# Hybrid decoder layer on 8 cores: the second norm's rows turned to feature order by DMA, not by TensorE

### What does this kernel compute?

```python
def rms_norm(x, g):
    xf = x.astype(jnp.float32)
    y = xf * lax.rsqrt(jnp.mean(xf * xf, axis=-1, keepdims=True) + RMS_EPS)
    return (y * g.astype(jnp.float32)).astype(x.dtype)

def hybrid_layer(h, ...):
    u = rms_norm(h, norm_mix_g)
    z = u @ w_in
    ...                                     # pooling branch y_pool, attention branch y_attn
    merged = jax.nn.sigmoid(z_gp) * y_pool + jax.nn.sigmoid(z_ga) * y_attn
    h = h + merged @ w_out                  # D_MODEL = 1024

    u2 = rms_norm(h, norm_mlp_g)            # the second norm
    h = h + jnp.square(jax.nn.relu(u2 @ w_up)) @ w_down      # D_FF = 4096
    return h
...
    h = rms_norm(h, norm_final_g)
```

### What does the change do?

For tile 0 nothing is changed. For tiles 1 to 7 ScalarE issues, for each block of 128 rows, one transposing DMA of 128 x 1024 bf16 from `ub` straight into `uT2`, one block behind its own norm work. TensorE's transposes of these tiles are gone. VectorE's multiplication by the gain waits for the DMA and works in place on `uT2`; the reuse of a `ub` buffer waits for the DMA that read it. ScalarE's norm work of the next tile begins once the last matmuls of up have ended.

```diff
@@ semaphores
+        d_T2 = [S("d_T2a"), S("d_T2b")]
@@ TensorE
                 for d in range(4):
                     for b in range(TB):
                         dn_group(t, d, b)
-                        if d == 1 and t + 1 < nt:
-                            transposes2(t + 1, b)
@@ ScalarE
+            def turn(t, b):
+
+                n = TB * t + b
+                e.wait_ge(v_u2, n + 1)
+                e.dma_start(out=uT2[:, :, b * 128:(b + 1) * 128], in_=ub[:, n % 2, :], transpose=True).then_inc(d_T2[n % 2], 16)
+
...
                 if t + 1 < nt:
+                    e.wait_ge(p_up, 32 * (t + 1))
                     for b in range(TB):
                         norm2(t + 1, b)
+                        if b > 0:
+                            turn(t + 1, b - 1)
+                    turn(t + 1, TB - 1)
@@ VectorE, u2_rows
-                if n >= 2:
+                if n >= TB + 2:
+                    e.wait_ge(d_T2[n % 2], 16 * ((n - TB) // 2))
+                elif n >= 2:
                     e.wait_ge(p_T2, n - 1)
@@ VectorE, uT2_copy
-                e.wait_ge(p_T2, n + 1)
-                e.tensor_tensor(out=uT2[:, :, b * 128:(b + 1) * 128], in0=bankT(4 + b), in1=g_mlp,
-                                op=ALU.mult).then_inc(v_uT2, 1)
+                rows = uT2[:, :, b * 128:(b + 1) * 128]
+                if t == 0:
+                    e.wait_ge(p_T2, n + 1)
+                    e.tensor_tensor(out=rows, in0=bankT(4 + b), in1=g_mlp, op=ALU.mult).then_inc(v_uT2, 1)
+                else:
+                    e.wait_ge(d_T2[n % 2], 16 * ((n - TB) // 2 + 1))
+                    e.tensor_tensor(out=rows, in0=rows, in1=g_mlp, op=ALU.mult).then_inc(v_uT2, 1)
```

### What does the profiler show before the change?

The page is one execution under the profiler, slowest core; times in us unless marked ns, Lnnn a source line. Parts: engine busy times, 40 slices in busy tenths (PEclk is TensorE's granted clock), DMA queues, the critical chain, the costliest instruction groups (busy, mean ns, idle before and its releaser), DMA issues.

```text
span 1930.1 us, 27613 instructions; the slowest of 8 cores (1925.9 to 1930.1 us)
## 1 busy us (share of the span) xinstructions
PE 1883.9 (98%) x9882; PEld 856.7 (44%) x9882; DVE 646.4 (33%) x959; ACT 615.6 (32%) x1034; POOL 440.1 (23%) x416
## 2 busy tenths in 40 slices
PE   5999999999999999999999999999999999999998
PEld 2534444444444434444444444444444444444443
DVE  4264624526254473231232142042142132123202
ACT  2554654555555433213112211310410311311221
POOL 1343224041300002403302401600610520330240
PEclk9999999999999999999999999999999999999999
DMA  9947558485562576565545646646737556553451
GB/s 176 228 96 184 92 128 151 93 194 92 128 175 88 191 246 211 213 221 195 218 171 204 236 157 236 233 160 218 253 140 250 199 193 219 186 218 131 161 188 44
DMA packets 45700, 343.42 MB, mean 178 GB/s; under 512 B 4352, under 2 KB 4480, under 8 KB 25856
## 3 DMA queue, kind: packets, MB, share of 16 engines
q1 hardware_dynamic: 36480, 306.81, 45.2%
q0 software_dynamic: 9088, 34.83, 12.1%
HBM read 321.93 MB, written 75.50 MB: 206 GB/s over the span
## 4 chain that ended last, share of the span: by engine, by line
PE 91%; DVE 3%; DMA 2%; issue 1%; ACT 1%; POOL 1%; DVEq 0%; SPq 0%; ACTq 0%; POOLq 0%
PE ps L284 52%; PE ps L507 23%; PE ps L317 5%; PE ps L471 5%; PE ps L416 2%; PE ps L378 1%; DMA XZ<-xT_own 1%; PE ps L408 1%; PE ps L481 1%; DMA wA<-w_in 1%; DMA G<-xT_pro 1%; DVE UTT L818 1%; POOL ub L1133 0%; DVE gfin_sb L867 0%; DVE QO L872 0%
## 5 line engine op out<-in xcount | busy, mean ns | idle before, releaser
L284 PE MATMUL ps<-UTT,wA 128*128 128x512 bf16 x3776 | 831.7, 379 | 0.4 <-ACT HID L641 0.4
L284 PEld LDWEIGHTS ps<-UTT,wA 128*128 128x128 bf16 x3776 | 364.7, 98 | 453.7 <-issue 22.8
L1169 POOL TENSOR_TENSOR HID<-UTT 128x512 bf16<-128x512 f32 x256 | 280.6, 1100 | 914.9 <-ACT UTT L803 914.9
L507 PE MATMUL ps<-wA,HID 128*128 128x512 bf16 x2048 | 447.9, 379 | 0.0
L803 ACT ACTIVATE UTT<-ps 128x512 f32<-128x512 f32 x256 | 152.9, 597 | 638.0 <-PE ps L284 633.7
L507 PEld LDWEIGHTS ps<-wA,HID 128*128 128x128 bf16 x2048 | 199.2, 98 | 235.0
L884 DVE TENSOR_TENSOR G<-ps,G 128x512 bf16<-128x512 f32 x56 | 38.6, 691 | 282.1 <-PE ps L284 282.1
L317 PE MATMUL ps<-wA,UTT 128*128 128x512 bf16 x512 | 122.3, 384 | 4.8 <-DMA wA<-w_in 2.5
L471 PE MATMUL ps<-wA,QO 128*128 128x512 bf16 x512 | 113.8, 379 | 4.0 <-DVE QO L901 3.8
L699 ACT ACTIVATE G<-ps 128x512 bf16<-128x512 f32 x128 | 75.0, 597 | 124.3 <-PE ps L284 124.2
L284 PE MATMUL ps<-PL,wA 128*128 128x512 bf16 x512 | 112.7, 379 | 0.5 <-DVE wA L897 0.5
(11 more groups left out here) (113 smaller groups left out, 1265.2 us busy)
## 6 DMA issues: line engine op xcount, KB each, us to landing
wA<-w_up_bf SPq DMA_DIRECT2D x32, 2048.0 KB, 9.3
wA<-w_dn_bf SPq DMA_DIRECT2D x32, 2048.0 KB, 7.9
XZ<-xT_own SPq DMA_DIRECT2D x32, 512.0 KB, 8.6
gates_s<-G SPq DMA_DIRECT2D x16, 1024.0 KB, 8.7
wA<-w_comb SPq DMA_DIRECT2D x8, 2048.0 KB, 15.4
XZ<-x_own SPq DMA_DIRECT2D x8, 2048.0 KB, 10.2
wA<-w_out_bf SPq DMA_DIRECT2D x8, 2048.0 KB, 9.7
out<-XZ SPq DMA_DIRECT2D x32, 512.0 KB, 12.1
```

The source lines that it names most:

```text
L284: ins = e.matmul(out, lhsT=lhs(kc), rhs=rhs(kc), start=(kc == 0), stop=(kc == nk - 1))
L507: ins = e.matmul(bank(bk), lhsT=HID[:, kh * 16 + kc, b * 128:(b + 1) * 128], rhs=w[:, kc, :], start=(kh == 0 and kc == 0), stop=(kh == 1 a ...
L1169: e.tensor_tensor(out=HID[:, c, :], in0=rtmp[:, c % 4, :], in1=rtmp[:, c % 4, :], op=ALU.mult).then_inc(g_sq, 1)
```

### How long did it take before?

| what | before |
|---|---|
| time, median of 3 | 1932.02 us (1931.27 to 1932.53) |
| profiled execution, its own time | 1931.68 us |
| its span, slowest core (all cores) | 1930.1 us (1925.9 to 1930.1) |
| TensorE matmuls busy | 1883.9 us, 98% |
| VectorE busy | 646.4 us, 33% |
| ScalarE busy | 615.6 us, 32% |
| GpSimd busy | 440.1 us, 23% |
| granted TensorE clock | 0.999 |
| share of TensorE in the chain that ended last | 91% |

### What happened to the run time?

The edit saved 0.68% of the run time.

The changed kernel took 1918.1, 1918.2 and 1920.2 us, with a ratio to the kernel before of 0.9932 (95% interval 0.9917 to 0.9947): about 13 us less. The profiled execution took 1918.1 us, its slowest core 1916.5 us (all cores 1913.3 to 1916.5).

A forecast was written before the change was run, and what follows sets the result against it. TensorE was taken to bound the second phase; 1932.0 us minus 12.6 us for 28 removed transpose batches, with nothing added for the hidden DMAs, gave 1919.4 us, range 1916.5 to 1924.

The forecast's parts named there:

- The term that carried the sum: TensorE in down, second phase: 28 removed batches of eight transposes at 0.45 us each save 12.6 us, all on the path.
- Nothing of the DMAs shows: Under down: the 28 added transposing DMAs of 256 KB stay hidden and add nothing to the time.
- The step that missed: Down of a tile: two rounds at plain landing times (9.3 to 12.1 us) take some 28 us, ending 25 us before up.
- The strongest way to slower: Transposing DMAs land late; at 30 us per round up waits about 12 us in 7 tiles, 2003 us; slower had 0.14.

### Why was the prediction right, and where one step missed?

**The main cause.** The time fell because TensorE, which bounds the second phase, no longer issues 28 batches of eight 128-column transposes among the matmuls of down. With the batches put back alone, on constants and waited for by nobody, the kernel took 1932.1 us against 1932.0 before, and the stretch from down of tile 0 to up of tile 7 went back from 969.69 us to 982.19 us. That is 12.50 us, 0.446 us for each batch.

**The term that carried the sum.** The forecast priced a batch at 0.45 us, the distance between its start and the next, and not at its length of 0.61 us, which overlaps the next matmul. 28 x 0.45 = 12.6 us stands against 12.50 us in the stretch. By the length it would have been 17.1 us, and 1914.9 us. That the forecast time, 1919.4 us, lies so near the executions (1918.1 to 1920.2 us) is in part luck: the profiled spans differ by 1.1 us more than the stretch, ahead of it, where nothing was changed. The Trainium skill, "TensorE: Matmul & The Clock Gate", section "Wait — 56ns, not 53.3ns?", has 55.6 ns from start to start for back-to-back matmuls of 128 columns at the fast clock. By that figure eight take an estimated 0.445 us, and this case's trace agrees with 0.446 us.

**Nothing of the DMAs shows.** The forecast said that the transposing DMAs would be hidden under down. They are: with neither transposes nor DMAs, so that up works on stale rows, the same stretch takes 969.68 us, and 969.69 us with them. VectorE's multiplication stays at 1.23 us whether it reads PSUM or SBUF, and it is off TensorE's path.

**The step that missed: how far from the edge.** The forecast let the DMAs of a tile, in two rounds of two blocks, and VectorE's work end 25 us ahead of up. On the slowest core the room was 29.5 us in the last such tile, the very tile whose rows it had read, but 9.9 to 11.2 us in the six others, and on core 7 it was 1.7 us in one tile. The time of a landing was taken from plain transfers (9.3 to 12.1 us) as if it were the same at any moment. The first pair of blocks does land so; the second pair is issued just when SyncE issues a weight unit of 2 MB and four loads of 1 MB (pooled, gate and attention rows), and landed up to 28.5 us after its issue, up to 37.0 us on core 7. In the last tile those four loads are not there. With the four loads and what follows them held back until the rows are turned, the last multiplication of the worst tile ended 27.0 us after the start of down in place of 45.4, on no core did a DMA need more than 13.6 us, and the time stayed at 1919.8 us (one execution). So this is the cause of the lateness, and it costs nothing here. The Trainium skill, "DMA: Bandwidth & Descriptors", section "Issuing engines are not separate DMA queues", says that DMAs of SyncE, ScalarE and GpSimd run on the same 16 engines and interleave. The runs agree: on the slowest core the latest DMA of ScalarE's queue landed after 28.5 us beside SyncE's loads, and after 10.7 us with them held.

**The strongest way to slower was real, and closer than it looked.** The forecast named late landings as the way to a slower kernel and priced them at 30 us for each of the two rounds, 2003 us in all. By its own figures (53.2 us from the first rows to up, 3.8 us of VectorE's work) the limit is 24.7 us a round, and at 30 us the wait is 10.6 us a tile and not about 12, some 1994 us in all. With each block turned twice the kernel took 1996.3 us, but not in that way: the waits were two on the slowest core, of 45.1 and 32.0 us, not one in each of seven tiles, and that the two totals lie close is luck. With the loads held as well, all 56 transposing DMAs of every core landed within 11.6 us and the time was 1918.6 us. So the stalls need both, the double number of transposes and their meeting with the loads; neither alone made TensorE wait. Why the meeting turned into stalls of tens of us on some cores, while three of the eight had none, stays open. What the trace shows is that during the 45.1 us the 16 DMA engines counted as busy (share 0.90 to 1.54) and moved only 60 to 158 GB/s, against 371 GB/s at a share of 1.05 between 1160 and 1170 us.

### What carries over to other kernels?

When TensorE has no gap, moving a transposition off it is worth the distance between starts of its instructions, and each one removed pays in full, provided that the replacement ends before its reader comes. Read the room for the replacement in the tile with the most DMA traffic, not in the last one, and on every core, not only the slowest; look at what the other queues issue at the same time. Where the margin is thin, let the loads that are needed later wait until the transfers that are needed sooner have landed.

### What did the runs show of the hardware?

- A transposing DMA occupied the 16 DMA engines longer per byte than SyncE's plain ones: 2.5% of the span for 7.34 MB against 45.8% for 306.81 MB, which is 0.34% and 0.15% per MB, 2.3 times; the page's software queue, q0, with 12.7% for 34.83 MB, took 0.36% per MB. It moves in 1056 packets (29568 / 28), of 248 bytes on average. The Trainium skill, "Advanced Engine Details and Errata", section "X-Bar Transpose (TRN2)", states that transpose DMAs are as fast as regular ones; this case's trace does not agree for 256 KB from SBUF to SBUF, and the measurement decides.
- ScalarE is held while it issues a transposing DMA: 2.5 us in the median and up to 23.0 us on the profiled core, where the plain issues of SyncE shown above took 0.32 to 0.39 us, and one 1.70 us. The longest stands in down of tile 2, where the DMA engines were busy with a share of 0.84 and then 1.02; on cores 1 and 4 no issue took more than 3.6 us. It cost nothing here because ScalarE had no other work until up.
- In the 45.1 us wait of TensorE its granted clock fell, and came back after the work began again. Windows of core 5 with each block turned twice (stretch, length, busy us of the engines, PEclk, DMA share, GB/s):

```profile
1190.00:1200.00 10.00, 0.00 (x0) 0.00 (x0) 0.00 (x0) 0.00 (x0) 0.00 (x0) 0.50 1.54 100
...
1231.00:1233.00 2.00, 1.88 (x5) 0.73 (x6) 2.00 (x4) 0.00 (x0) 0.00 (x0) 0.50 0.00 0
1233.00:1235.00 2.00, 2.00 (x9) 0.79 (x8) 0.97 (x2) 0.56 (x1) 0.00 (x0) 0.81 0.00 0
1235.00:1240.00 5.00, 5.00 (x25) 2.29 (x24) 1.42 (x2) 3.08 (x8) 2.92 (x3) 1.00 0.02 3
```

  0.50 is 1.2 GHz, 1.00 is 2.4 GHz. The 256 matmuls of up took 56.69 us after this wait, 58.23 us after the one of 31.98 us, where the clock was 0.50 up to 1575 us, and 55.42 us in the tiles without a wait. So the stalls cost 1.3 and 2.8 us beyond their own length.
